# Two transformer blocks in one launch: low halves ahead of a norm's wait, function tables loaded early, a first unit multiplied by halves

**Trace summary.** The page is one execution under the profiler, slowest core; times in us unless marked ns, Lnnn a source line. Parts: engine busy times, 40 slices in busy tenths (PEclk is TensorE's granted clock), DMA queues, the critical chain, the costliest instruction groups (busy, mean ns, idle before and its releaser), DMA issues.

```text
span 2987.1 us, 56856 instructions
## 1 busy us (share of the span) xinstructions
PE 2937.4 (98%) x24301; PEld 2844.0 (95%) x24301; DVE 1694.1 (57%) x2636; ACT 1249.5 (42%) x1851; POOL 53.3 (2%) x102
## 2 busy tenths in 40 slices
PE   8999999999999999999999999999999999999999
PEld 7999999999999999898888888899999999999999
DVE  5467756545545445755666656666665554554444
ACT  4355444333333334544333333455443333333433
POOL 1000000000000000000000000000000000000000
PEclk9999999999999999999999999999999999999999
DMA  6566445555555555455233234445555555555553
GB/s 226 195 172 173 142 156 174 189 185 183 183 183 184 188 188 186 142 175 146 82 93 90 80 86 134 108 128 159 187 179 183 186 184 190 183 183 183 184 187 135
DMA packets 370318, 485.03 MB, mean 162 GB/s; under 512 B 12359, under 2 KB 181654, under 8 KB 370150
## 3 DMA queue, kind: packets, MB, share of 16 engines
q1 hardware_dynamic: 362752, 471.55, 50.0%
q0 software_dynamic: 4112, 7.88, 0.9%
q10 hardware_dynamic: 3302, 3.39, 0.4%
HBM read 475.76 MB, written 7.01 MB: 162 GB/s over the span
## 4 chain that ended last, share of the span: by engine, by line
PE 93%; DVE 5%; ACT 1%; issue 1%; DMA 0%; SPq 0%; ACTq 0%
PE psum L368 22%; PE psum L367 22%; PE psum L366 22%; PE psum L519 5%; PE psum L523 5%; PE psum L521 5%; PE psum L1759 3%; DVE w_lo L320 1%; PE psum L1741 0%; PE psum L348 0%; PE psum L349 0%; PE psum L350 0%; PE psum L2547 0%; DVE act_lo L754 0%; DMA w_raw<-w_in 0%
## 5 line engine op out<-in xcount | busy, mean ns | idle before, releaser
L367 PE MATMUL psum<-act_lo,w_hi 128*128 128x256 f32 (+1 forms) x5648 | 1593.5, 282 | 0.0
L368 PE MATMUL psum<-act_hi,w_lo 128*128 128x256 f32 (+1 forms) x5648 | 1592.9, 282 | 0.0
L366 PE MATMUL psum<-act_hi,w_hi 128*128 128x256 f32 (+1 forms) x5648 | 1587.4, 281 | 4.3 <-DVE w_lo L320 4.3
L320 DVE TENSOR_TENSOR w_lo<-w_raw,w_hi 128x1024 fp32r<-128x1024 f32 x728 | 859.2, 1222 | 864.9 <-ACT w_hi L311 864.8
L311 ACT ACTIVATE w_hi<-w_raw 128x1024 fp32r<-128x1024 f32 x728 | 730.9, 1051 | 1166.5 <-PE psum L368 1161.0
L366 PEld LDWEIGHTS psum<-act_hi,w_hi 128*128 128x128 f32 x5648 | 1067.1, 189 | 7.9 <-DVE w_lo L320 4.9
L368 PEld LDWEIGHTS psum<-act_hi,w_lo 128*128 128x128 f32 x5648 | 1068.6, 189 | 0.0
L367 PEld LDWEIGHTS psum<-act_lo,w_hi 128*128 128x128 f32 x5648 | 1060.0, 188 | 0.2
L519 PE MATMUL psum<-act_hi,w_hi 128*128 128x256 f32 (+1 forms) x1280 | 392.0, 306 | 0.0
L523 PE MATMUL psum<-act_hi,w_lo 128*128 128x256 f32 (+1 forms) x1280 | 364.8, 285 | 0.0
L521 PE MATMUL psum<-act_lo,w_hi 128*128 128x256 f32 (+1 forms) x1280 | 364.4, 285 | 0.0
(11 more groups left out here) (387 smaller groups left out, 1693.7 us busy)
## 6 DMA issues: line engine op xcount, KB each, us to landing
w_raw<-w_in SPq DMA_DIRECT2D x128, 1024.0 KB, 5.7
w_raw<-w_down SPq DMA_DIRECT2D x88, 1024.0 KB, 5.0
w_raw<-w_gate_up SPq DMA_DIRECT2D x88, 1024.0 KB, 5.1
w_raw<-w_gate SPq DMA_DIRECT2D x44, 1024.0 KB, 5.1
w_raw<-w_up SPq DMA_DIRECT2D x44, 1024.0 KB, 5.2
w_raw<-w_out SPq DMA_DIRECT2D x16, 1024.0 KB, 5.2
w_raw<-w_o SPq DMA_DIRECT2D x16, 1024.0 KB, 5.0
w_raw<-w_branch_a SPq DMA_DIRECT2D x8, 1024.0 KB, 5.0
```

The costliest lines, as they stand in the source:

```text
L320: nc.vector.tensor_tensor(w_lo[:, s % 2, 2 * h:2 * h + 2, 0:wd], w_raw[:, s % RAW, 2 * h:2 * h + 2, 0:wd], w_hi[:, s % 2, 2 * h:2 * h + 2, ...
L366: pe.matmul(dst, w1, x1, start=first, stop=False, skip_group_check=True)
L367: pe.matmul(dst, w1, x0, start=False, stop=False, skip_group_check=True)
L368: mm = pe.matmul(dst, w0, x1, start=False, stop=stop and k == UNIT_K - 1, skip_group_check=True)
```

**Old kernel.**

| | before |
|---|---|
| time, median of three runs | 2987.59 us |
| the profiled execution | 2988.91 us, span 2987.1 us |
| TensorE (PE) busy | 2937.4 us, 98% of the span |
| VectorE (DVE) busy | 1694.1 us, 57% |
| ScalarE (ACT) busy | 1249.5 us, 42% |
| GpSimd (POOL) busy | 53.3 us, 2% |
| TensorE's granted clock, mean | 0.994 of full speed |
| chain that ended last | PE 93%, DVE 5%, ACT 1%, issue 1% |
| HBM traffic | 162 GB/s over the span |

**Computes.**

```python
# block 1
proj = rms_norm(x, norm_mix_pre) @ w_in            # six parts of 1024 columns
a = diff_attention(q, k, v, lam, rel_bias)         # 8 heads, two softmaxes each
a = rms_norm(a, subln_gain, 1e-5) * (1 - lambda_init)
c = rms_norm(gate_b * short_conv(gate_c * hc, conv_w), conv_norm_gain)
x = x + rms_norm(concat([a, c]) @ w_out, norm_mix_post)
hn = rms_norm(x, norm_ffn_pre)
x = x + rms_norm((silu(hn @ w_gate) * (hn @ w_up)) @ w_down, norm_ffn_post)   # 5632 wide
# block 2
h = concat([meta_tokens, x])
z_rwkv, z_fox, z_gate = split(rms(h, norm1_g) @ w_in_2)
y_a = rwkv7(lerp(z_rwkv, shifted))                 # tanh, sigmoid, exp, and a scan
y_b = fox(z_fox)                                   # attention with forget gates, 16 heads
h = h + (g_a * (y_a @ w_branch_a) + g_b * (y_b @ w_branch_b)) @ w_o
gate, up = split(rms(h, norm2_g) @ w_gate_up)
return (h + (silu(gate) * up) @ w_down_2)[:, 16:]
```

**Modification.** At four norms, VectorE makes the low halves of one more unit before it computes the norm's inverse, and leaves them out of their old place (`apart`); ScalarE makes that unit's high halves ahead of `rstd` (the hooks move from (1, 1) to (1, 2) and from 5 to 6, and the Silu of each iteration from unit 5 to 6). At nine places a one-column activation into an unused tile calls a function so that its table is loaded there. In `unit_mm` with `by_k` (the first group of a product's first iteration), TensorE waits for each half of the low part where it needs it, and no longer for both at the start.

```diff
@@ unit_mm
-            pe.wait_ge(lo_ready, 2 * u + 2)
             if by_k is not None:
                 for k in range(UNIT_K):
+                    if k % 2 == 0:
+                        pe.wait_ge(lo_ready, 2 * u + k // 2 + 1)
                     pe.wait_ge(act_lo_ready, by_k + k0 + k + 1)
...
                 return
+            pe.wait_ge(lo_ready, 2 * u + 2)
@@ new helper
+        def table(f):
+            n = next(tables_in)
+            nc.scalar.activation(unused[:, n:n + 1], lam[:, 7:8], f)
@@ stream_dve
-                    if not isinstance(i, int) or i > 0 or s >= made:
+                    if not isinstance(i, int) or (i > 0 or s >= made) and (i, s) not in apart:
                         unit_lo(lin, i, s)
@@ ffn_silu
-            return {5: silu}
+            return {6: silu}
@@ Post.act_hooks
-                        rstd_at: [norm_rstd(self.norm, self.tok)]}
+                        rstd_at: [norm_rstd(self.norm, self.tok)]
+                        + [lambda: table(ACT.Silu)] * (self.nxt == "ffn")}
@@ mixer_act, behind the last head
+            table(ACT.Sqrt)
@@ rwkv_act: ahead of the squares; behind the Sigmoid; behind the Sqrt of rows_kk; behind y_sq
+            table(ACT.Tanh)
+            table(ACT.Sqrt)
+            table(ACT.Tanh)
+            table(ACT.Sqrt)
@@ fox_act, behind the Sqrt of rows_qk
+            table(ACT.Exp)
@@ scalar: w_in, ffn, rkv, behind branch, ffn2
-                                   (1, 1): [norm_rstd("pre", X), start_act_lambda]}, made=1)
+                                   (1, 2): [norm_rstd("pre", X), start_act_lambda]}, made=1)
-            stream_act(L["ffn"], p.act_hooks(5), ffn_silu(L["ffn"], 0), made=2)
+            stream_act(L["ffn"], p.act_hooks(6), ffn_silu(L["ffn"], 0), made=2)
-            p.sqrt_table()
+            table(ACT.Sqrt)
-            stream_act(L["rkv"], both(p.act_hooks((1, 1)), all_lerps(shifted, 2)), made=2)
+            stream_act(L["rkv"], both(p.act_hooks((1, 2)), all_lerps(shifted, 2)), made=2)
+            table(ACT.Sqrt)
-            stream_act(L["ffn2"], {2: [lambda: last_square(3)], 5: [norm_rstd("n2", X)]},
+            stream_act(L["ffn2"], {2: [lambda: last_square(3)],
+                                     6: [norm_rstd("n2", X), lambda: table(ACT.Silu)]},
@@ vector: to_proj, ffn_take, to_z, ffn2_take (each at its first evacuation)
+                    unit_lo(lin, 1, 1)
+                    start_dve_vec1()
                     norm_inv("pre", X, PRE_BANK)()
-                    start_dve_vec1()
+                    unit_lo(L["ffn"], 0, 5)
                     posts[0].norm_inv()
+                        unit_lo(L["rkv"], 1, 1)
                         posts[1].norm_inv()
+                    unit_lo(L["ffn2"], 0, 5)
                     norm_inv("n2", X, LAST_MEAN)()
```

More of the change, by code:

```diff
@@ L1 @@
+import itertools
 import math
@@ L161, in transformer_pair_kernel @@
         f_bias = sb("f_bias", [P, 1])
+        unused = sb("unused", [P, 16])
+        tables_in = itertools.count()
         arena = sb("arena", [P, ARENA])
@@ L400, in stream_act, with stream_dve @@
             repeat(nc.scalar, lin.iters, body, lin.unrolled)
-        def stream_dve(lin, evac, hooks={}, made=0, ahead=None):
+        def stream_dve(lin, evac, hooks={}, made=0, ahead=None, apart=()):
             n, groups = len(lin.units), lin.tiles // 4
@@ L833, in square_last @@
                     nc.scalar.activation(f_sq[:, k], f_out[:, k], ACT.Square).then_inc(post_sq, 1)
-            def sqrt_table(self):
-                nc.scalar.activation(half_a0[:, 0:1], lam[:, 7:8], ACT.Sqrt)
             def part(self, g):
@@ L2843, in _ @@
                 {at: [lambda n=n: start_dve_lines(n)] for n, at in enumerate(((2, 2), (2, 3), (2, 4), (3, 1)))}),
-                       made=1,
+                       made=1, apart=[(1, 1)],
                        ahead=lambda: sides.append(ready_beside(side_dve((L["conv"], conv_evac)))))
@@ L2855, in ffn_take @@
                 if isinstance(i, int) and i == 0 and g == 0:
+                    unit_lo(L["ffn"], 0, 5)
                     posts[0].norm_inv()
                 evac(i, g)
-            stream_dve(L["ffn"], ffn_take, p.dve_hooks(), made=1,
+            stream_dve(L["ffn"], ffn_take, p.dve_hooks(), made=1, apart=[(0, 5)],
                        ahead=down_ahead(L["down"], ACT_BASE["down"]))
@@ L2878, in to_z @@
                 return evac
-            stream_dve(L["rkv"], to_z(0), both(p.dve_hooks(), {(1, 0): [lerp_ready]}, all_lerps(lerp, 3)), made=1, ahead=lambda: unit_lo(L["lora"], 0, 0))
+            stream_dve(L["rkv"], to_z(0), both(p.dve_hooks(), {(1, 0): [lerp_ready]}, all_lerps(lerp, 3)), made=1, apart=[(1, 1)],
+                       ahead=lambda: unit_lo(L["lora"], 0, 0))
             stream_dve(L["lora"], to_z(24, lora_w), lerps(lerp, 6, 3), made=1,
@@ L2914, in ffn2_take @@
                 evac2(i, g)
-            stream_dve(L["ffn2"], ffn2_take, {2: [lambda: last_norm.group_part(3)]}, made=2,
+            stream_dve(L["ffn2"], ffn2_take, {2: [lambda: last_norm.group_part(3)]}, made=2, apart=[(0, 5)],
                        ahead=down_ahead(L["down2"], ACT_BASE["down2"]))
```

**Effect.** About level: a run takes 0.45% less time than it did.

The kernel after takes 2973.67 us (median of six runs, 2971.48 to 2976.68), the kernel before 2987.72 us in the same comparison (six runs, 2984.29 to 2992.1): 14.05 us less, a ratio of 0.9955 with a 95% interval of 0.9943 to 0.9966. The profiled execution took 2971.84 us with a span of 2969.7 us.

A forecast was written before the change was run, and what follows sets the result against it. TensorE was taken as the bound, busy 2937.4 of 2987.1 us. Norms 4.0, start 2.0 and table loads 3.1 sum to 9.1 us, less about one: 2979.5 us predicted, range 2975.5 to 2984.5.

The forecast's parts named there:

- Three table loads: Sqrt loads of 1.28 us before short ScalarE results TensorE waits for; loading early should save 3.1 us in all.
- The norms: Stops behind the four norms, where TensorE waits for low halves; making these ahead of the norm should save 4.0 us.
- The start: TensorE's 2.5 us wait for the first unit's second half; starting on the first half should save about 2.0 us.
- The tables ahead of the scan and behind it: Two of three Sqrt loads whose early placing should end TensorE waits, within 3.1 us for all three.
- a DMA wait: Right behind the third Sqrt load, 1.8 us; may take over a removed stop, so about one us was taken off.
- The other loads: Loads for Silu, Tanh and Exp; claimed to end no wait of TensorE, with no gain counted.
- The rival way, to a slower kernel,: At four norms, late bank read delays next unit's fourth tile, about 1 us each; added loads delay halves; 2993 us; slower: 0.04.

**Why the prediction was wrong.**

The direction was right and every stop that was to go went; the size was short. The forecast was 8.1 us less, the result 14.05.

**The failed step: a stop was priced at its idle time alone.** Three table loads were put at the 1.1, 1.0 and 1.0 us that TensorE waited behind them. The one in the first mixer was worth 4.2 us: with that single early call in the kernel before, the stretch from the mixer's norm sum to the output product's last sum took 132.11 us for 136.32, and the kernel 2983.3 us. The difference from the 1.0 us stop, 3.2 us, is TensorE's clock. Behind the 1.0 us stop the granted clock fell to 0.50 for two short stretches, the 1.2 GHz level, and 12 us held 64 matmuls; without the stop it stayed at 1.00, which is 2.4 GHz, and 12 us held 95. With the whole change and three ScalarE copies put in the load's old place, a stop of 0.5 us with no table load near, the same 0.72 mean came back and the stretch took 3.7 us more. In five traces with a stop there the clock fell each time, in three without it never. This is the main cause of the miss: 3.2 of some 5.9 us. The Trainium skill, "TensorE: Matmul & The Clock Gate", section "What's actually happening", says that the array's clock has these two levels and that they follow how busy the engine has been; the windows of 0.50 and 1.00 agree with the two levels. Nothing in the waits of the kernel before shows it; its granted clock in windows of 2 us does, and the forecast didn't use it.

**The norms: right in kind, too small.** Four stops, 4.0 us, were to go by making the next low halves first. All four went. Between marks the first gave 2.1 us, the second 1.1, the third 0.6 and the fourth 1.0: 4.8 us, since all but the third gave 0.2 to 0.3 us more than their waits of 1.8, 0.8 and 0.8 us. In the kernel before, and in that kernel with only the first units taken by halves, the first norm's stop of 1.8 us also had a half clock behind it, worth another 1.6 us (250.2 for 248.6); in two other kernels with the same stop it hadn't. With the stop removed it was there in none of four. On the mean of the four with the stop that is 0.8 us, which the forecast put at nothing; with two against two, that the stop is its cause is likely and not shown.

**The start: right in size, one step misread.** 2.0 us were forecast for beginning the first unit on its first half; with the wait for the first load of x taken off it was 1.9 us (means of four traces each). The forecast put two k-tiles at 2.8 us of matmuls. The first 24 matmuls, which are two k-tiles, stood about 0.21 us apart in the kernel after and took some 5 us; only then came the 0.12 us of the plain stream. That left the second half more time, so the step did no harm. The profile's granted clock reads 1.00 there all the same: at the start of the launch the spacing of the matmuls shows the half speed, and the clock row doesn't.

**The tables ahead of the scan and behind it: right in kind.** The first one gave its 1.0 us (4.5 us for 5.5 between two marks). The other gave 1.3 us (44.5 to 44.7 us for 45.8 to 46.1 in traces with no half clock there). The forecast took off about 1 us for a DMA wait that would take over; this is its second step that failed, since that wait didn't grow: it was 1.1 us for 1.8. The other loads were called harmless. In the whole change they end no wait; but with the early loads put alone into the kernel before, the Silu loads stood ahead of high halves that TensorE was waiting for and cost 2.3 us at two norms. The parts aren't independent.

**The sum that holds:** 1.9 (start) + 4.8 (norms) + 0.8 (half clock at the first) + 4.2 (first mixer) + 1.0 and 1.3 (around the scan) = 14.0 us, for 14.05 measured. The close match is partly luck: the 95% interval of the measured fall is 10.2 to 17.0 us. The two profiled executions differ by more, 17.4 us. There another 3.5 us lie behind the scan, where the clock had also fallen in the kernel before; with the early loads the clock still fell there in two traces of four, so the change isn't shown to have brought that. And the scan itself took 1.4 us longer in the kernel after, by clock falls at other steps.

**The rival way, to a slower kernel,** was that the next unit's fourth tile waits for the bank of the norm's sum. It didn't happen: TensorE has no wait left at the four norms in the profile after. At the second norm the read of that bank begins at 461.42 us, 2.3 us after the low halves do, and no wait of TensorE follows from it.

The Trainium skill, "ScalarE: Activation LUTs", section "What ACT_TABLE_LOAD costs", gives 1283 ns for a load, as the traces do (1.28 us), and 2.66 us for a switch with its drain. In the kernel before the mixer's load began at 305.00 us, 0.02 us behind the instruction ahead of it, and its Sqrt at 306.29, so here the switch cost 1.29 us; the measurement decides.

**What to carry to other kernels.**

Before pricing a short stop of TensorE, read the granted clock in narrow windows for some 20 us behind it: a 1.0 us stop between small attention steps was worth 4.2 us. Load a function's table early, but not ahead of work that another engine is waiting for (that cost 2.3 us here); first move the work, then the load. Where runs spread by more than the effect, compare the time between two fixed marks in the chains of several variants: it told 4.2 from 1.0 us where the medians of four or five runs could not.

**What the runs showed of the hardware.**

Stops of one length differ. In the mixer a stop of 0.5 to 1.0 us brought half clock in five traces out of five, and no stop none in three. At the first norm a stop of 1.8 us brought it in two of four; at the feed-forward norms stops of 0.8 and even 1.9 us brought none. The work around them differs, which no run tested as the cause: of the 54 matmuls in the 8 us up to 304 us, just ahead of the mixer's stop, 16 are the norm's sum and took 3.55 us, and behind the stop come 8 small ones in 1.99 us, while in the plain stream 16 us hold 137, at the same granted clock of 1.00.

Some falls have no part in the change. One in the scan came in all eight traces, some 350 us behind the Sqrt's matmuls ahead of it; the others in the scan came at steps that differ from trace to trace. Behind the scan the clock fell in the kernel before, in that kernel with the early loads alone and in the kernel after less the mixer's early call, and not in the five others, of which two have the Sqrt's load early there and three have it late. This is a part of the spread of the times: over the runs of the kernel before a mean granted clock of 0.997 went with a span of 2979.5 us and 0.992 with 2989.1 to 2992.4. Why a fall comes at one step and not at the next stays open.
